# The softmax shift row of the attention: diagonal tiles from GpSimd and one matmul, or four plain fp32 matmuls with the identity

## Chip, cores and metric

One core of one Trainium2 chip runs the whole layer as one program. The metric is device time in microseconds (us) of one execution. The kernel before takes 3342.18 us (median of 3 runs, 3338.41 to 3344.96).

## What is computed

One residual block over 2048 tokens of width 1024. After a combined input projection it has two branches: sparse attention (8 query heads of 64, 2 key heads; an indexer picks up to 256 keys per query) and an mLSTM with a chunkwise scan (4 heads of 128). Both are projected, gated, summed and added to the input, and a mixture of 32 experts follows. The change lies in the softmax of the attention:

```
logits = q k^T * scale                 # per query and head, over the selected keys
logits = where(valid, logits, -1e30)
p      = softmax(logits)               # = exp(logits - max) / sum
y      = p v
```

## The kernel before

The program runs in stages: projection, indexer with top-256 selection (up to about 1182 us of the span), then `attend_and_recur` (to about 1861 us), then output projection, router and experts. The change touches `attend_and_recur` alone.

**Steps.** `STEPS` has 32 entries, one per block of 128 queries n (0 to 15) and key head v (2). Step s handles the 4 query heads of v together (R4 = 4, so 4 x 128 = 512 columns), and has n + 1 units, one for each 128 keys j. There are 272 units in all, numbered f. Each engine runs its own program through these units, in an order written out by hand, with semaphores between engines; `side(f)` puts the work of the mLSTM (16 chunks, one for each 15 units) and of its convolution among them.

**The maximum, ahead of use.** Four steps ahead (AHEAD = 4) TensorE computes ordinary logits, queries on partitions (`logits`, L2214, tile `t_L`, 3 buffers). VectorE adds the mask and takes the maximum (`maximum`, L2464), and at the end of a step `negated` (L2475) writes the negated maxima, 4 numbers per query partition, into `nmx` (`t_neg_max`, ring of 6 steps).

**The shift row.** The exponentials are taken of transposed logits (keys on partitions), where the maximum of each query is a row along the columns. To get that row, GpSimd's `diagonal(s)` (L2128) multiplies the identity by the negated maxima: four 128x128 tiles, `t_diag_max`. GpSimd does it for step s + 4 after the side work of step s. TensorE's `shift_row(s)` (L2222) then multiplies a matrix `t_to_row`, which is 1 in column 64 and 0 elsewhere, with the 512 columns of the four tiles: one fp32r matmul, whose row 64 holds the negated maxima. ScalarE's `shift_row` (L2346) copies rows 64 to 127 into partitions 64 and up of `Q2` (`t_q_shift`).

**A unit.** `logits_t` (L2241, L2242, L2243) adds three matmuls in one buffer of `t_ST` (2 buffers): keys by queries, mask, and a product of 65 partitions whose last partition is a row of ones in `K2` (`t_k_shift`) and the shift row in `Q2`. ScalarE takes the exponential (L2434) and casts its high part (L2417), VectorE computes the low part (L2471), and 4 units later TensorE multiplies both with the values (`values`, L2254, L2255, L2257, into `t_O`). The shift row of step s + 1 uses the same two `t_ST` buffers: on TensorE it stands right behind `logits_t(s, 0)`, on ScalarE its copy stands between the exponential and the cast of unit (s, 0). On TensorE `values`, `logits` of step s + 4 and the side work follow.

**GpSimd's other work.** At the start: identities, masks, `t_to_row`, and rows of ones in `t_k_shift` (L2120, and L2182 after the first four diagonals and the low part of the first values). Per chunk of the mLSTM: L2144, L2150, L2158, L2175 on 128x512 tiles, and a chain of six small operations, L2164 to L2169, that starts when VectorE has `t_m_ss` and ends with `t_m_sc`, for which VectorE's L2566 waits. All of it is in one queue with `diagonal`.

**Plain fp32 matmuls that are there already.** The mLSTM's products (L2281, L2304, L2305, L2311) have operands that are declared fp32 and not fp32r.

Of the kernel before, what the change touches and what calls it, by code (L numbers as in the profile page):

```python
# [8 lines left out]
F32 = mybir.dt.float32  # L9
F32R = mybir.dt.float32r  # L10
# [3 lines left out]
ALU = mybir.AluOpType  # L14
ACT = mybir.ActivationFunctionType
AX = mybir.AxisListType

P = 128
# [7 lines left out]
AH, AKV, AD = 8, 2, 64  # L26
# [84 lines left out]
def identity(nc, pool, tile, sem):  # L111

    nc.gpsimd.memset(tile, 0.0).then_inc(sem, 1)
    pool.wait_ge(sem, 1)
    nc.gpsimd.affine_select(out=tile, in_=tile, compare_op=ALU.not_equal, fill=1.0, base=0,
                            pattern=[[-1, P]], channel_multiplier=1).then_inc(sem, 1)
# [1297 lines left out]
def width(n):  # L1414

    return P * (n + 1)
# [403 lines left out]
def attend_and_recur(pg):  # L1820

    nc, i = pg.nc, pg.i
# [7 lines left out]
    R4, E1, HALO = AH // AKV, MD + 1, CONV - 1  # L1830
    KS_SCALE = MD ** -0.5
    AHEAD, RING = 4, 6
    STEPS = [(n, v) for n in range(NT) for v in range(AKV)]
    FIRST = [sum(n + 1 for n, _ in STEPS[:s]) for s in range(len(STEPS) + 1)]
    FLAT = FIRST[-1]
    at_nm, at_st, at = {0: 0}, {}, 1
# [6 lines left out]
    def parts(n):  # L1843
        return [(a, min(width(n), a + 512)) for a in range(0, width(n), 512)]
# [22 lines left out]
    with ExitStack() as c:  # L1867
        sb = lambda n, s, d=F32: c.enter_context(nc.sbuf_tensor("t_" + n, s, d))
        sem = pg.semaphores(c, "t_")
        idb, mxp = sb("ident_b", [P, P], BF16), sb("max_part", [P, 2, R4, 4])  # L1870
        KS, K2 = sb("k", [P, AKV, SEQ], F32R), sb("k_shift", [P, AKV, SEQ], F32R)
        Q, Q2 = sb("q", [P, 4, AH, P], F32R), sb("q_shift", [P, 4, AH, P], F32R)
# [4 lines left out]
        VR = sb("v", [P, 4, AKV, AD])  # L1877
        VH, VL = sb("v_hi", [P, NT, AKV, AD + 1], F32R), sb("v_lo", [P, NT, AKV, AD], F32R)
        PH, PL = sb("probT_hi", [P, LAG + 1, 512], F32R), sb("probT_lo", [P, LAG - 1, 512], F32R)
        D, ROW = sb("diag_max", [P, RING, R4, P], F32R), sb("to_row", [P, P], F32R)  # L1880
        idf = sb("ident", [P, P])
        junk = sb("junk", [P, 2, 512], BF16)
        nmx = sb("neg_max", [P, RING, R4])
        PT = sb("probT", [P, 4, 512])
        L = c.enter_context(nc.psum_tensor("t_L", [P, 3, 512], F32))
        ST = c.enter_context(nc.psum_tensor("t_ST", [P, 2, 512], F32))
# [23 lines left out]
        setup, idf_ok, idb_ok, row_ok = (sem(n) for n in ("setup", "idf_ok", "idb_ok", "row_ok"))  # L1910
# [2 lines left out]
        q_in = [sem(f"q_in{b}") for b in range(4)]  # L1913
        mk_in = [sem(f"mask_in{b}") for b in range(4)]
        y_st = [sem(f"y_stored{b}") for b in range(2)]
        mk_set, l_ok, mx_ok, nm_ok, d_ok, st_ok, p_ok, ph_ok, pl_ok, pv_ok, ou_ok, vh_ok, vl_ok = (sem(n) for n in (
            "mask_set", "l_ok", "mx_ok", "nm_ok", "d_ok", "st_ok", "p_ok", "p_hi_ok", "p_lo_ok", "pv_ok", "out_ok", "v_hi_ok", "v_lo_ok"))
        g_w, g_ex, g_tr, g_ev, g_dma, own_s = (sem("g_" + n) for n in ("w", "ex", "tr", "ev", "dma", "own"))
        ss_ok, sc_ok, own_g = sem("m_ss_ok"), sem("m_scale_ok"), sem("own_g")
        g_in, c_in, taps = pg.sw_sem("t_g_in"), pg.sw_sem("t_u_in"), sem("u_taps_ok")  # L1920
# [175 lines left out]
        def _(pool):  # L2096
            g = nc.gpsimd
            own, small = Steps(pool, setup), Steps(pool, own_g)
# [4 lines left out]
            pool.dma_start(bf[:, :], i["b_fgate"]).then_inc(g_in, 16)  # L2103
            pool.dma_start(wt[:, :, :], i["w_conv_mlstm"]).then_inc(c_in, 16)
            pool.dma_start(bt[:, :], i["b_conv_mlstm"]).then_inc(c_in, 16)
            identity(nc, pool, idb[:, :], idb_ok)
            identity(nc, pool, idf[:, :], idf_ok)
            pool.wait_ge(idb_ok, 2)
# [6 lines left out]
                own(g.memset(MB[:, n, 0:width(n)], 0.0))  # L2115
                own(g.memset(MB[0:AD, n, width(n) - AD:width(n)], NEG))
            pool.sem_inc(mk_set, 1)
            own(g.memset(ROW[:, :].bitcast(F32), 0.0))
            own(g.memset(ROW[:, AD:AD + 1].bitcast(F32), 1.0))
            own(g.memset(K2[AD:AD + 1, :, 0:512].bitcast(F32), 1.0))  # L2120
            g.memset(VH[:, :, :, AD:AD + 1].bitcast(F32), 1.0).then_inc(row_ok, 1)

            def diagonal(s):
                pool.wait_ge(nm_ok, s + 1)
                if s >= RING:
                    pool.wait_ge(st_ok, at_nm[s - RING] + 1)
                for h in range(R4):
                    last = g.tensor_scalar(D[:, s % RING, h, :], idf[:, :], nmx[:, s % RING, h:h + 1], None, ALU.mult)  # L2128
                last.then_inc(d_ok, 1)

            def values_low(q):
                pool.wait_ge(vh_ok, q + 1)
                g.tensor_tensor(VL[:, 4 * q:4 * q + 4, :, :], VR[:, :, :, :], VH[:, 4 * q:4 * q + 4, :, 0:AD].bitcast(F32), ALU.subtract).then_inc(vl_ok, 1)
# [40 lines left out]
                        pool.wait_ge(yt_ps, k)  # L2174
                    g.tensor_tensor(T2[:, :, :], T1[:, :, :], GN[:, :, :], ALU.mult).then_inc(h_ok, 1)  # L2175
            pool.wait_ge(row_ok, 1)
            for s in range(AHEAD):
                diagonal(s)
            values_low(0)
            pool.wait_ge(vl_ok, 1)  # L2180
            pool.wait_ge(d_ok, AHEAD)
            g.memset(K2[AD:AD + 1, :, 512:SEQ].bitcast(F32), 1.0).then_inc(row_ok, 1)  # L2182
            pool.wait_ge(row_ok, 2)
            own(g.memset(CAUS[:, :], 0.0))
# [7 lines left out]
            for s, (n, v) in enumerate(STEPS):  # L2192
                for j in range(n + 1):
                    side(FIRST[s] + j)
                if s + AHEAD < len(STEPS):
                    diagonal(s + AHEAD)
            for f in range(FLAT, FLAT + 20):
                side(f)

# [1 line left out]
        def _(pe):  # L2201
# [14 lines left out]
            def shift_row(s):  # L2216

                u = at_nm[s]
                pe.wait_ge(d_ok, s + 1)
                if u >= 2:  # L2220
                    pe.wait_ge(p_ok, u - 1)
                nc.tensor.matmul(ST[:, u % 2, :], ROW[:, :], D[:, s % RING, :, :].rearrange("p h n -> p (h n)"),  # L2222
                                 start=True, stop=True).then_inc(st_ok, 1)

            def logits_t(s, j):

# [89 lines left out]
                    made += 1  # L2316
            pe.wait_ge(row_ok, 1)
            pe.wait_ge(idb_ok, 2)
            shift_row(0)
            before = []  # L2320
            for s, (n, v) in enumerate(STEPS):
                x = 0
                for j in range(n + 1):
                    logits_t(s, j)
                    if j == 0 and s + 1 < len(STEPS):
                        shift_row(s + 1)
                    if len(before) == LAG:
                        values(*before.pop(0))
                    before.append((s, j))
                    while x < due(s, j):  # L2330
                        logits(s + AHEAD, x)
                        made, x = made + 1, x + 1
                    side(FIRST[s] + j)
# [6 lines left out]
        def _(act):  # L2340
            a = nc.scalar

            def shift_row(s):
                n, v = STEPS[s]
                act.wait_ge(st_ok, at_nm[s] + 1)
                a.copy(Q2[AD:P, n % 4, v * R4:(v + 1) * R4, :],  # L2346
                       ST[AD:P, at_nm[s] % 2, :].rearrange("p (h n) -> p h n", n=P)).then_inc(p_ok, 1)

            def side(f):
                if f == 1:  # L2350
# [68 lines left out]
            def out(s):  # L2419
                act.wait_ge(pv_ok, FIRST[s + 1])  # L2420
                if s >= 2:
                    act.wait_ge(y_st[s % 2], 48 * (s // 2))
                a.copy(OU[:, s % 2, :, :], O[0:AD + 1, :, :]).then_inc(ou_ok, 1)
            shift_row(0)
            values_high(0)
            for s, (n, v) in enumerate(STEPS):
                for j in range(n + 1):
                    u, f = at_st[s, j], FIRST[s] + j
# [18 lines left out]
        def _(dve):  # L2447
            v_ = nc.vector
            own = Steps(dve, own_s)
# [22 lines left out]

            def negated(s, seen):
                dve.wait_ge(mx_ok, seen)
                v_.tensor_reduce(nmx[:, s % RING, :], mxp[:, s % 2, :, 0:len(parts(STEPS[s][0]))], AX.X, ALU.max, negate=True).then_inc(nm_ok, 1)  # L2475

            def side(f):
                if f == 0:
# [93 lines left out]
            for s in range(AHEAD):  # L2572
                for x in range(LOG[s]):
                    maximum(s, x, seen)
                    seen += 1
                negated(s, seen)
# [20 lines left out]
def build(nc, ins, out):  # L2597
    pg = Prog(nc, ins)
    pg.out = out
    with ExitStack() as c:  # L2600
        h_hi = c.enter_context(nc.sbuf_tensor("h_hi", [P, KT, SEQ], F32R))
        h_lo = c.enter_context(nc.sbuf_tensor("h_lo", [P, KT, SEQ], F32R))
        w_raw = c.enter_context(nc.sbuf_tensor("w_raw", [P, KT, P], F32))
        w_hi = c.enter_context(nc.sbuf_tensor("w_hi", [P, 2, KT, P], F32R))
        w_lo = c.enter_context(nc.sbuf_tensor("w_lo", [P, 2, KT, P], F32R))
        project_head(pg, h_hi, h_lo, w_raw, w_hi, w_lo)
        tail_and_index(pg, h_hi, h_lo, w_raw, w_hi, w_lo)
    attend_and_recur(pg)
    with ExitStack() as c:
        LG, BI = c.enter_context(nc.sbuf_tensor("logits", [P, NT, NG + NE], F32)), c.enter_context(nc.sbuf_tensor("router_bias", [P, 1, NG + NE], F32))  # L2610
        c.enter_context(nc.sbuf_tensor("to_512_bytes", [P, 120], F32))
        merge_and_output(pg, LG, BI)
        route_and_experts(pg, LG, BI)
# [15 lines left out]
```

## Time and profile before

| | |
|---|---|
| runs | 3342.18 us (3338.41 to 3344.96) |
| profiled execution | 3342.22 us, its span 3340.6 us |
| busy: TensorE, VectorE, ScalarE, GpSimd | 88%, 78%, 60%, 17% of the span |
| stage of the change | about 1182 to 1861 us of the span |
| mean granted TensorE clock | 0.95 |

Busy time is summed over instructions of an engine. The end of a matmul is modelled, and matmuls in a stream overlap in the profile, so their pace is read from the distance of their starts. Idle time in a row is that of the engine just before the instruction, with what ended it.

### The profile page before, as it was taken

The page shows a single profiled execution, that of the slowest core. Times are in us where ns is not written, and L with a number is a line of the kernel's source. Part 1 is how long each engine was busy: PE and PEld are TensorE (multiplying, and loading weights), DVE is VectorE, ACT ScalarE, POOL GpSimd, SP SyncE. Part 2 cuts the span into 40 slices and gives each one's busy share as a digit, 9 for nine tenths or more (in the row PEclk, how much of TensorE's full clock was granted, in tenths as well). Part 3 has the DMA queues.
Part 4 walks back from the last instruction along what each step waited for, and adds up shares of the span by engine and source line. Part 5 has one row for each costly group of instructions (what it writes and reads, how often), then busy time and mean ns, then how long its engine had stood idle before and what let it go on. Part 6 is the DMA issues. An engine that isn't in the chain of part 4 may idle for free. (4 is left out here: it accounts for less than half of the span.)

```text
span 3340.6 us, 46369 instructions
## 1 busy us (share of the span) xinstructions
PE 2956.1 (88%) x13280; PEld 2272.7 (68%) x13280; DVE 2595.8 (78%) x3864; ACT 1988.8 (60%) x2851; POOL 566.7 (17%) x720
## 2 busy tenths in 40 slices
PE   7998899899899957889889699997599999999990
PEld 5766768678678735556556477776488888888870
DVE  6577589899989968888885445442899999999985
ACT  5322468577678546667667433331477777777770
POOL 0211110100000053343433100000111111111115
PEclk9999999999999979999999799998799999999995
DMA  3222534332212265566333556653479789667868
GB/s 126 89 70 76 147 96 127 98 122 89 71 60 76 67 151 133 127 111 124 98 61 65 157 183 194 172 158 113 159 281 347 293 296 355 247 244 263 307 247 338
DMA packets 378860, 546.04 MB, mean 163 GB/s; under 512 B 32528, under 2 KB 213440, under 8 KB 378576
## 3 DMA queue, kind: packets, MB, share of 16 engines
q1 hardware_dynamic: 346368, 434.02, 42.4%
q0 software_dynamic: 28448, 100.94, 8.1%
q10 hardware_dynamic: 3888, 9.18, 0.7%
q8 instruction: 76, 1.25, 0.2%
q14 instruction: 80, 0.66, 0.1%
HBM read 510.70 MB, written 138.19 MB: 194 GB/s over the span
## 5 line engine op out<-in xcount | busy, mean ns | idle before, releaser
L915 DVE TENSOR_TENSOR e_w_lo<-e_raw,e_w_hi 128x1024 fp32r<-128x1024 f32 x386 | 446.6, 1217 | 2.8 <-ACT e_w_hi L772 2.8
L1585 PE MATMUL x_ps<-h_hi,w_hi 128*128 128x512 f32 (+1 forms) x992 | 390.6, 394 | 6.1 <-PEq L90 5.0
L1585 PE MATMUL x_ps<-h_lo,w_hi 128*128 128x512 f32 (+1 forms) x992 | 388.8, 392 | 0.0
L1585 PE MATMUL x_ps<-h_hi,w_lo 128*128 128x512 f32 (+1 forms) x992 | 388.3, 391 | 0.0
L772 ACT CAST e_w_hi<-e_raw 128x1024 fp32r<-128x1024 f32 x386 | 377.3, 1054 | 4.8 <-PE e_pG L710 4.5
L1772 DVE TENSOR_SCALAR_CACHE_REDUCE x_relu<-x_score,x_cand 128x1024 uint8<-128x1024 f32 (+3 forms) x217 | 315.6, 1486 | 3.6
L1687 ACT ACTIVATE x_relu<-x_score,x_cand 128x896 int8<-128x896 f32 (+3 forms) x217 | 281.0, 1296 | 59.5 <-DVE x_cand L1779 59.3
L2464 DVE CUSTOM_DVE_ANT_0 t_junk<-t_L,t_mask 128x512 bf16<-128x512 f32 (+3 forms) x320 | 186.1, 604 | 83.4 <-PE t_L L2214 81.8
L710 PE MATMUL e_pG<-e_w_hi,e_x_hi 128*128 128x512 f32 x768 | 246.7, 402 | 3.6 <-DVE e_x_lo L910 2.4
L2434 ACT ACTIVATE t_probT<-t_ST 128x512 f32<-128x512 f32 x272 | 161.4, 593 | 136.6 <-PE t_ST L2243 123.2
L710 PE MATMUL e_pG<-e_w_lo,e_x_hi 128*128 128x512 f32 x768 | 242.6, 397 | 0.0
L710 PE MATMUL e_pG<-e_w_hi,e_x_lo 128*128 128x512 f32 x768 | 242.1, 396 | 0.0
L2471 DVE TENSOR_TENSOR t_probT_lo<-t_probT,t_probT_hi 128x512 fp32r<-128x512 f32 x272 | 208.6, 772 | 31.0 <-PE t_O L2257 29.6
L927 DVE TENSOR_TENSOR e_w_lo<-e_raw,e_w_hi 128x1024 fp32r<-128x1024 f32 x192 | 222.4, 1220 | 11.8 <-ACT e_w_hi L785 11.8
L1585 PEld LDWEIGHTS x_ps<-h_hi,w_hi 128*128 128x128 f32 (+1 forms) x992 | 185.3, 187 | 48.2 <-issue 5.4
L1585 PEld LDWEIGHTS x_ps<-h_hi,w_lo 128*128 128x128 f32 (+1 forms) x992 | 185.4, 187 | 42.4
L1585 PEld LDWEIGHTS x_ps<-h_lo,w_hi 128*128 128x128 f32 (+1 forms) x992 | 185.5, 187 | 38.1
L785 ACT CAST e_w_hi<-e_raw 128x1024 fp32r<-128x1024 f32 x192 | 187.5, 1061 | 0.0
L1664 ACT ACTIVATE x_relu<-x_z 128x896 f32<-128x896 f32 (+5 forms) x176 | 141.4, 818 | 65.6 <-DVE x_score L1739 28.9
L2417 ACT CAST t_probT_hi<-t_probT 128x512 fp32r<-128x512 f32 x272 | 168.7, 620 | 8.4
L710 PEld LDWEIGHTS e_pG<-e_w_lo,e_x_hi 128*128 128x128 f32 x768 | 145.3, 189 | 34.8
L710 PEld LDWEIGHTS e_pG<-e_w_hi,e_x_lo 128*128 128x128 f32 x768 | 145.1, 189 | 35.0
(422 smaller groups left out, 6804.3 us busy)
## 6 DMA issues: line engine op xcount, KB each, us to landing
e_raw<-in_w_exp_gate SPq DMA_DIRECT2D x392, 256.0 KB
e_raw<-in_w_exp_up SPq DMA_DIRECT2D x392, 256.0 KB
e_raw<-in_w_exp_down SPq DMA_DIRECT2D x192, 512.0 KB
projT<-x_out SPq DMA_DIRECT2D x120, 256.0 KB, 3.0
slot_out<-e_y POOLq DMA_DIRECT2D x48, 512.0 KB
w_raw<-in_w_in SPq DMA_DIRECT2D x40, 512.0 KB, 5.2
o_gate<-projT SPq DMA_DIRECT2D x32, 512.0 KB
slot_out<-x_zeros SPq DMA_DIRECT2D x31, 512.0 KB
```

The costliest lines, as they stand in the source:

```text
L710: last = nc.tensor.matmul(psG[:, q, :], x[:, k, :], w[:, k, q * DE:(q + 1) * DE], start=(k == 0 and r == 0), stop=(k == KT - 1 and r == 2))
L772: nc.scalar.copy(w_hi[:, u, :], raw[:, u, :]).then_inc(gh, 1)
L785: nc.scalar.copy(w_hi[:, KT + k, :], raw[:, KT + k, :]).then_inc(dh, 1)
L915: nc.vector.tensor_tensor(w_lo[:, u, :], raw[:, u, :], w_hi[:, u, :].bitcast(F32), ALU.subtract).then_inc(gl, 1)
L927: nc.vector.tensor_tensor(w_lo[:, KT + k, :], raw[:, KT + k, :], w_hi[:, KT + k, :].bitcast(F32), ALU.subtract).then_inc(dl, 1)
L1585: last = nc.tensor.matmul(ps[0:w, u % 4, :], wt[:, m % 2, kk, 0:w], ht[:, kk, q * 512:(q + 1) * 512], start=(kk == 0 and s == 0), stop=(kk ...
L1687: nc.scalar.activation(unused[j][:, 0:width(n)], S[:, j, 0:width(n)], ACT.Sign, bias=cand[:, j:j + 1].bitcast(F32), accum_out=cnt[:, j:j + ...
L1772: last = v.tensor_scalar(unused[j][:, 0:width(n)], S[:, j, 0:width(n)], cand[:, j:j + 1].bitcast(F32), 0.0, ALU.is_ge, ALU.add, accum_out= ...
L2417: a.copy(PH[:, f % (LAG + 1), :], PT[:, f % 4, :]).then_inc(ph_ok, 1)
L2434: a.activation(PT[:, f % 4, :], ST[:, u % 2, :], ACT.Exp).then_inc(p_ok, 1)
L2464: v_.tensor_tensor_reduce(junk[:, seen % 2, 0:hi - lo], L[:, seen % 3, 0:hi - lo], MB[:, n % 4, lo:hi], 1.0, -3e38, ALU.add, ALU.max, mxp[ ...
L2471: v_.tensor_tensor(PL[:, f % (LAG - 1), :], PT[:, f % 4, :], PH[:, f % (LAG + 1), :].bitcast(F32), ALU.subtract).then_inc(pl_ok, 1)
```

## The change

`diagonal`, its tiles `D`, and the matrix `ROW` are gone, and with them the semaphore `d_ok`. `nmx` becomes a tile of 65 columns for each ring slot and head: columns 0 to 63 are set to zero once by GpSimd, column 64 is what `negated` writes. `shift_row` on TensorE is four plain fp32 matmuls, one per head, with the 65-column tile as the stationary operand and the fp32 identity as the moving one; their output is 65 partitions, row 64 of which is the row wanted. TensorE waits for VectorE's `nm_ok` directly. VectorE's `negated` has a wait more, for the shift row of six steps before. ScalarE copies one partition instead of 64.

```diff
-        D, ROW = sb("diag_max", [P, RING, R4, P], F32R), sb("to_row", [P, P], F32R)
-        nmx = sb("neg_max", [P, RING, R4])
+        nmx = sb("neg_max", [P, RING, R4, AD + 1])
 ...
+            g.memset(nmx[:, :, :, 0:AD], 0.0).then_inc(nm_set, 1)
             identity(nc, pool, idb[:, :], idb_ok)
 ...
-            own(g.memset(ROW[:, :].bitcast(F32), 0.0))
-            own(g.memset(ROW[:, AD:AD + 1].bitcast(F32), 1.0))
 ...
-            def diagonal(s):
-                pool.wait_ge(nm_ok, s + 1)
-                if s >= RING:
-                    pool.wait_ge(st_ok, at_nm[s - RING] + 1)
-                for h in range(R4):
-                    last = g.tensor_scalar(D[:, s % RING, h, :], idf[:, :], nmx[:, s % RING, h:h + 1], None, ALU.mult)
-                last.then_inc(d_ok, 1)
 ...
-            for s in range(AHEAD):
-                diagonal(s)
             values_low(0)
             pool.wait_ge(vl_ok, 1)
-            pool.wait_ge(d_ok, AHEAD)
 ...
-                if s + AHEAD < len(STEPS):
-                    diagonal(s + AHEAD)
 ...
-                pe.wait_ge(d_ok, s + 1)
+                pe.wait_ge(nm_ok, s + 1)
                 if u >= 2:
                     pe.wait_ge(p_ok, u - 1)
-                nc.tensor.matmul(ST[:, u % 2, :], ROW[:, :], D[:, s % RING, :, :].rearrange("p h n -> p (h n)"),
-                                 start=True, stop=True).then_inc(st_ok, 1)
+                for h in range(R4):
+                    last = nc.tensor.matmul(ST[0:AD + 1, u % 2, h * P:(h + 1) * P], nmx[:, s % RING, h, :], idf[:, :], start=True, stop=True)
+                last.then_inc(st_ok, 1)
 ...
+            pe.wait_ge(idf_ok, 2)
+            pe.wait_ge(nm_set, 1)
             shift_row(0)
 ...
-                a.copy(Q2[AD:P, n % 4, v * R4:(v + 1) * R4, :],
-                       ST[AD:P, at_nm[s] % 2, :].rearrange("p (h n) -> p h n", n=P)).then_inc(p_ok, 1)
+                a.copy(Q2[AD:AD + 1, n % 4, v * R4:(v + 1) * R4, :],
+                       ST[AD:AD + 1, at_nm[s] % 2, :].rearrange("p (h n) -> p h n", n=P)).then_inc(p_ok, 1)
 ...
                 dve.wait_ge(mx_ok, seen)
-                v_.tensor_reduce(nmx[:, s % RING, :], mxp[:, s % 2, :, 0:len(parts(STEPS[s][0]))], AX.X, ALU.max, negate=True).then_inc(nm_ok, 1)
+                if s >= RING:
+                    dve.wait_ge(st_ok, at_nm[s - RING] + 1)
+                v_.tensor_reduce(nmx[:, s % RING, :, AD], mxp[:, s % 2, :, 0:len(parts(STEPS[s][0]))], AX.X, ALU.max, negate=True).then_inc(nm_ok, 1)
```

## Rows read from the trace of the kernel before

**Rows 1.** Busy time by stretch: stretch, its us, busy us by engine, PEclk, DMA, GB/s.
```profile
1201.00:1212.00 11.00, 7.97 (x19) 4.88 (x20) 7.84 (x27) 8.02 (x13) 10.67 (x19) 0.60 1.13 253
1212.00:1297.00 85.00, 64.84 (x239) 39.24 (x238) 79.43 (x212) 57.83 (x99) 33.49 (x39) 0.86 0.51 122
1304.00:1745.00 441.00, 392.95 (x1862) 260.11 (x1862) 375.12 (x844) 302.55 (x551) 171.66 (x195) 0.96 0.50 108
1745.00:1800.00 55.00, 52.86 (x270) 34.61 (x270) 32.36 (x49) 42.77 (x80) 20.08 (x24) 1.00 0.39 71
```

**Rows 2.** Waits from 1304 to 1745 us: who waited for whom, total us, times, longest.
```profile
ACT t_probT L2434 <- PE t_ST L2243: 91.6, 80, 3.5
DVE t_junk L2464 <- PE t_L L2214: 51.2, 48, 7.3
...
PE t_ST L2241 <- ACT t_probT L2434: 14.7, 6, 6.8
...
DVE t_m_T L2566 <- POOL t_m_sc L2169: 9.4, 8, 2.6
```

**Rows 3.** All that writes or reads `t_diag_max`: duration ns min/median/max, starts; then who waited.
```profile
L2128 POOL TENSOR_SCALAR t_diag_max<-t_ident,t_neg_max x128: 592/613/1503, 1197.6 to 1749.2; 128x128 fp32r<-128x128 f32 x128
L2222 PE MATMUL t_ST<-t_diag_max,t_to_row x32: 392/396/628, 1201.7 to 1798.9; 128*128 128x512 f32 x32
...
  ACT t_q_shift L2346: 28.1, 1
```

**Rows 4.** Timeline of TensorE around one shift row: start us, us, instruction.
```profile
1505.06 0.39 PE L2222 MATMUL t_ST<-t_diag_max,t_to_row 128*128 128x512 f32 x1
1505.29 0.39 PE L2254 MATMUL t_O<-t_probT_hi,t_v_hi 128*65 128x512 f32 x1
```

**Rows 5.** Timeline of TensorE, first and last of 8 pairs of plain fp32 matmuls.
```profile
1511.63 0.39 PE L2304 MATMUL t_B<-t_m_CN,t_m_QW 128*128 128x129 f32 x2
...
1513.19 0.39 PE L2305 MATMUL t_B<-t_m_VO,t_m_PT 128*128 128x129 f32 x2
```

**Rows 6.** Timeline of ScalarE: the exponential ahead of the copy of that shift row.
```profile
1505.26 0.60 ACT L2434 ACTIVATE t_probT<-t_ST 128x512 f32<-128x512 f32 x1 [0.68 <-PE t_ST L2243]
```

**Rows 7.** Timeline of the stage's start, all engines.
```profile
1205.53 0.56 DVE L2464 CUSTOM_DVE_ANT_0 t_junk<-t_L,t_mask 128x384 bf16<-128x384 f32 x1 [2.98 <-PE t_L L2214]
...
1207.94 0.63 PE L2222 MATMUL t_ST<-t_diag_max,t_to_row 128*128 128x512 f32 x1
...
1208.17 2.65 POOL L2182 MEMSET t_k_shift<- 1x3072 f32 x1
...
1208.37 1.16 PE L2214 MATMUL t_L<-t_k,t_q 128*128 128x384 f32 x3
```

**Rows 8.** Timeline of VectorE, then of TensorE, from 1208 us.
```profile
1208.22 0.28 DVE L2481 SCALAR_TENSOR_TENSOR t_g_l<-t_g_F 64x128 f32<-64x128 f32 x1
1208.54 2.36 DVE L2482 TENSOR_SCALAR t_g_F<-t_g_F 64x128 f32<-64x128 f32 x1
...
1211.78 0.44 PE L2214 MATMUL t_L<-t_k,t_q 128*128 128x384 f32 x1 [2.25 <-DVE t_max_part L2464]
```

**Rows 9.** Timeline of GpSimd: a memset of 516 columns, and the first diagonals.
```profile
1211.71 0.53 POOL L2190 MEMSET t_m_CN<- 128x516 f32 x1
...
1197.65 3.52 POOL L2128 TENSOR_SCALAR t_diag_max<-t_ident,t_neg_max 128x128 fp32r<-128x128 f32 x6 [7.58 <-DVE t_neg_max L2475]
```

**Rows 10.** Timeline around one chain of GpSimd's small operations.
```profile
1482.80 2.10 POOL L2128 TENSOR_SCALAR t_diag_max<-t_ident,t_neg_max 128x128 fp32r<-128x128 f32 x3
...
1484.95 1.75 DVE L2471 TENSOR_TENSOR t_probT_lo<-t_probT,t_probT_hi 128x512 fp32r<-128x512 f32 x1
1486.12 1.48 POOL L2164 TENSOR_TENSOR t_m_rec<-t_m_den,t_m_powers 128x4 f32<-128x4 f32 x1
...
1491.46 0.69 DVE L2566 TENSOR_TENSOR t_m_T<-t_m_N,t_m_sc 128x512 f32<-128x512 f32 x1 [1.51 <-POOL t_m_sc L2169]
```

**Rows 11.** Costliest groups, 1180 to 1900 us: busy us, mean ns, then idle before.
```profile
L2471 DVE TENSOR_TENSOR t_probT_lo<-t_probT,t_probT_hi 128x512 fp32r<-128x512 f32 x272 | 208.6, 772 | 31.0 <-PE t_O L2257 29.6 <-ACT t_probT_hi L2417 1.4
```

More of the change, by code:

```diff
@@ L1915, in attend_and_recur @@
         y_st = [sem(f"y_stored{b}") for b in range(2)]
-        mk_set, l_ok, mx_ok, nm_ok, d_ok, st_ok, p_ok, ph_ok, pl_ok, pv_ok, ou_ok, vh_ok, vl_ok = (sem(n) for n in (
-            "mask_set", "l_ok", "mx_ok", "nm_ok", "d_ok", "st_ok", "p_ok", "p_hi_ok", "p_lo_ok", "pv_ok", "out_ok", "v_hi_ok", "v_lo_ok"))
+        mk_set, l_ok, mx_ok, nm_ok, nm_set, st_ok, p_ok, ph_ok, pl_ok, pv_ok, ou_ok, vh_ok, vl_ok = (sem(n) for n in (
+            "mask_set", "l_ok", "mx_ok", "nm_ok", "nm_set", "st_ok", "p_ok", "p_hi_ok", "p_lo_ok", "pv_ok", "out_ok", "v_hi_ok", "v_lo_ok"))
         g_w, g_ex, g_tr, g_ev, g_dma, own_s = (sem("g_" + n) for n in ("w", "ex", "tr", "ev", "dma", "own"))
```

## The prediction

> **What bounds the kernel now.** The change lies in one stage, so I read that stage and not the page's shares. The first view is busy time by stretch [rows 1]. From 1212 to 1297 us VectorE is busy 79.4 of 85 us and TensorE 64.8: VectorE sets the pace. From 1304 to 1745 us, which holds 18 of the 32 shift rows, TensorE is busy 393 of 441 us, VectorE 375, ScalarE 303, GpSimd 172: two engines near the bound, neither alone. From 1745 to 1800 us the maxima are done, VectorE falls to 32 of 55 us, TensorE has 52.9: TensorE alone. The second view is the waits of the long stretch [rows 2]: VectorE waited 51.2 us for ordinary logits and ScalarE 91.6 us for transposed ones, both from TensorE, so most of VectorE's 66 idle us (441 - 375) are TensorE's doing. TensorE in turn has 48 idle us and waits for exponentials (14.7) and others. GpSimd appears once as one that others wait for, 9.4 us of VectorE before L2566. The third view is the tile that goes: nobody waits for GpSimd's diagonals, since they are made four steps ahead. In its rows only the very first copy waited for a shift row, 28.1 us at the stage's start [rows 3].
>
> So the change takes work from an engine that nobody waits for and gives work to one that others often wait for. What counts is how much it gives, and what share of that reaches the end.
>
> **Price of one shift row on TensorE.** Now: start at 1505.06, the next matmul at 1505.29, so 0.23 us in the stream; its own 0.39 is latency and overlaps [rows 4]. After: four plain fp32 products of 128 columns. The mLSTM has the same kind, 128x129: eight products show as x2 each, two instructions for one product. First starts at 1511.63, eighth at 1513.19: 1.56 us for seven, 0.223 us a product [rows 5]. Four: 0.89 us. The stationary operand has 65 columns in place of 128, which can only make its load shorter; the load is not the bound there or here, I take no gain. Per row +0.66 us, at full clock. If each shift row had to refill or drain the stream around it, at most one instruction's latency (0.39) comes on top; if the four products ran in one pass each, all four together would take the 0.23 us that 512 columns take now, and the addition would be 0. I take 0.66: it is the nearest kind. 32 rows: 21 us.
>
> At the stage's start the granted clock is low (0.60 on average from 1201 to 1212) [rows 1], and a shift row takes 0.43 us (1207.94 to 1208.37) [rows 7], 1.87 times as long. There three rows cost 3 more: 0.66 x 1.87 = 1.23 us each.
>
> **What of it reaches the end, stretch by stretch.** (The profiled execution took 3342.22 us for a span of 3340.6; the median of the runs is 3342.18, so one sum serves for both.)
> - Start, three rows. Row 0 stands ahead of the first copy (that 28.1 us wait), row 1 ahead of logits for which VectorE sits 2.98 us [rows 7]: both count in full, 2 x 1.23 = +2.5. Behind row 2 TensorE waits 2.25 us for VectorE [rows 8], which hides it.
> - 1212 to 1297 us, nine rows. VectorE has 93%, TensorE 20 idle us. A share of a sixth: 9 x 0.66 / 6 = +1.0.
> - 1304 to 1745 us, 18 rows, 11.9 us in all. TensorE's 48 idle us are over twice that, but a delay is only hidden where TensorE's next wait is for something that its own delay doesn't push back. With both engines near 85 to 89% and VectorE's idle time made by TensorE, I take half: +5.9. Bounds 0 and 11.9.
> - 1745 us on, two rows, TensorE has 96%: 0.9 of 1.3, +1.2.
> - ScalarE. The exponential of unit (s, 0) takes 0.60 us and starts when `logits_t` ends [rows 6]; the shift row now ends 0.23 us after that, under this cover. After, it takes 0.89, so the copy comes 0.3 us late, 32 times: 9.6 us. ScalarE has 138 idle us of 441, and the late cast feeds `values` four units on. A sixth: +1.6. Bounds 0 and 9.6.
>
> Sum of costs: 2.5 + 1.0 + 5.9 + 1.2 + 1.6 = 12.2 us.
>
> **What it gives back.**
> - GpSimd's queue. A block of four diagonals takes 2.4 us at the median of 613 ns, up to 1503 ns for one [rows 3]. Where it stands ahead of the chain L2164 to L2169 it delays it: diagonals until 1484.9, then the chain from 1486.12, then VectorE's L2566 at 1491.46 after 1.51 us of waiting [rows 10]. All such waits from 1304 to 1745 are 9.4 us [rows 2]. The others come from the chain's own length. I take half as the diagonals', 4.7, and half of that felt: -2.4. Bounds 0 and 9.4.
> - The row of ones. The memset L2182 (2.65 us, from 1208.17) runs beside VectorE's L2482, which takes 2.36 us where L2481 on as many elements takes 0.28 [rows 7, 8], and TensorE waits 2.25 us for VectorE just then. Without the four diagonals and their waits ahead of it the memset comes about as early as the first values allow, before these operations, which the dearer shift rows push back by 2.5 us. Then VectorE gets 2.1 us back: -1.9 with something for a rest of overlap. Bounds 0 and 2.3.
> - GpSimd's new memset: 24 x 64 = 1536 columns, three times the 516 that take 0.53 us, so an estimate of 1.6 us, in the setup, where GpSimd later idles 7.58 us before the first diagonal [rows 9]. The two memsets of `to_row` go. Nothing.
> - VectorE's new wait, on a shift row six steps old, is over long before; behind it stand only the maxima of the next step. `negated` writes four numbers as before. TensorE's waits for the identity and for `nm_set` are for work of the setup. ScalarE's copy has 512 columns either way. Together nothing; if the wait costs VectorE an issue slot, under 0.1 us each, at most 3 us.
>
> **Sum:** 12.2 - 2.4 - 1.9 = +7.9 us: 3350 us.
>
> **A rule against this.** L2471, with two inputs in SBUF, has a mean of 772 ns [rows 11], and one beside GpSimd's L2150, which ran just before the L2164 of the rows, took 1.75 us [rows 10]: two-input work on GpSimd can hold VectorE up, and both L2471 and L2150 stay. The Trainium skill ("SBUF — State Buffer", section "Who interferes with whom") says that a VectorE instruction with two SBUF inputs contends with a GpSimd instruction that reads SBUF, and that the one that comes second is fully blocked. The diagonals read SBUF; by the rule taking them out would free VectorE, and the sum would turn negative. The durations of the diagonals, 592 ns at least and 1503 at most [rows 3], say that here it is GpSimd that is stretched. What VectorE could gain is the second rival's first term.
>
> **The rivals.**
> 1. *Hidden.* TensorE's idle time takes nearly all: of the 18 rows a fifth counts (+2.4), the nine rows +0.5, ScalarE nothing; with start +2.5, end +1.2, relief -2.4 and -1.9: +2.3, 3344.5 us. For it: 48 idle us against 11.9. Against: VectorE's 51.2 us of waiting for TensorE.
> 2. *VectorE freed* (the other side: faster). The diagonals hold VectorE. Its long L2471, 772 ns against the 0.69 us of undisturbed two-input work as L2566 [rows 10, 11], are 272 x 0.08 = 22 us too much; if the diagonals made two thirds of it, VectorE gets 15 us, and with half of that felt and GpSimd's chain freed (-4.7), the start's -1.9, and the whole 12.2 of cost: -1.9 us; with TensorE's cost hidden as in rival 1 (2.4 + 0.5 + 2.5 + 1.2 = 6.6 instead of 12.2) it is 6.6 - 7.5 - 4.7 - 1.9 = -7.5, 3335 us, which is the time of this rival. It decides where VectorE paces: it needs at least 10 of the 22 us to be the diagonals' and TensorE's cost hidden. Against: the stretched diagonals.
> 3. *Carried in full.* Every row's 0.66 counts: 3 x 1.23 + 29 x 0.66 = 22.8, ScalarE's part 1.6, relief -4.3: +20, 3362 us. For it: in the last stretch TensorE leaves 2 us idle of 55. Against: 1212 to 1297.
> 4. *Not what it says:* the four products run in one pass each, like fp32r. Then 4 x 128 columns cost what one matmul of 512 does, and only the relief is left: -4, 3338 us. Against: x2 in rows 5 for operands declared in the same way.
>
> **Chances.** Forecast (3347 to 3357) 0.42, hidden 0.31, freed 0.11, in full 0.12, not what it says 0.04. What this kernel's measurement can tell from no change is about 0.2%, 6.7 us: 3335.5 to 3348.9. Slower by more: the forecast but for its low end (0.37) and all of the full case, 0.49. Within: the forecast's low end (0.05), most of hidden (0.28) and of the last rival (0.03), 0.36. Faster by more: the freed case (0.11) and the tails of hidden and of the last (0.04), 0.15. I predict 3350 us, range 3338 to 3364 us, which leaves out most of the freed case and the far end of the full one. Cases of both signs don't hold most of the chance, so one range stands.
>
> **What the profile after would show.** Price: the new shift row with x256 matmul instructions of about 0.27 us in TensorE's list, the next matmul's start 0.89 us after the first one's. Share: TensorE's idle time in the long stretch smaller by less than its new work, and the stage's end later by 6 to 10 us. ScalarE: its copy waiting for the shift row some 30 times, about 0.3 us each. Relief: L2566's waits near half of before; L2482 at about 0.3 us. Wrong if the stage ends earlier, if L2471's mean falls by 50 ns or more (rival 2), if the products come x128 (rival 4), or if the starts lie further apart than 0.12 us within the row, as a stream with gaps around each product would.

## The result, and the profile after

The changed kernel takes 3345.38 us in the median of 20 runs (3339.46 to 3351.2), the kernel before 3338.36 on the same chip; the ratio is 1.0022 [1.0015, 1.0029], 7.3 us more. The forecast was 3350 us, 7.9 more than the 3342.18 that the kernel before showed then. The total is near; two of its terms were not, and they cancelled. What follows takes them one by one.

First the new tile: all that writes or reads `t_neg_max` (duration ns min/median/max, starts, forms), then who waited for it. It stands where [rows 3] stood.

```profile
L2208 PEld LDWEIGHTS t_ST<-t_ident,t_neg_max x256: 133/138/235, 1200.1 to 1805.8; 128*65 128x65 f32 x128
L2208 PE MATMUL t_ST<-t_ident,t_neg_max x256: 270/273/421, 1200.3 to 1805.9; 128*65 128x128 f32 x128
...
L2105 POOL MEMSET t_neg_max<- x1: 1397/1397/1397, 1184.7 to 1184.7; 128x1536 f32 x1
...
  ACT t_q_shift L2334: 36.7, 20
```

256 instructions for 128 products: two for one, as read from [rows 5]. ScalarE's copy waited for the row 20 times, 36.7 us; the first wait is 28.97 of them, as it was 28.1 in [rows 3], so 7.7 us are new.

The timeline of the stage's start, for [rows 7, 8]: start us, us, instruction.

```profile
1204.84 2.65 POOL L2169 MEMSET t_k_shift<- 1x3072 f32 x1
...
1209.10 1.09 PE L2208 MATMUL t_ST<-t_ident,t_neg_max 128*65 128x128 f32 x8
1209.94 0.77 PE L2199 MATMUL t_L<-t_k,t_q 128*128 128x384 f32 x3
...
1211.99 1.04 PE L2208 MATMUL t_ST<-t_ident,t_neg_max 128*65 128x128 f32 x8
1212.79 0.71 PE L2199 MATMUL t_L<-t_k,t_q 128*128 128x512 f32 x2
...
1209.42 0.22 DVE L2472 TENSOR_SCALAR t_g_F<-t_g_F 64x128 f32<-64x128 f32 x1
```

The row of ones is written from 1204.84, 3.3 us earlier, no longer beside VectorE's operation on `t_g_F`, which takes 0.22 us where it took 2.36. A shift row takes 0.80 us at full clock (1211.99 to 1212.79), as it does in the long stretch, and 0.84 just before it; the forecast had 0.89.

Busy time by stretch, for [rows 1] (stretch, its us, busy us of PE, PEld, DVE, ACT, POOL, then PEclk, DMA share, GB/s):

```profile
1212.00:1297.00 85.00, 65.58 (x297) 43.65 (x296) 78.29 (x208) 59.27 (x101) 1.64 (x2) 0.92 0.47 119
1304.00:1745.00 441.00, 398.77 (x1958) 271.60 (x1959) 368.91 (x835) 297.54 (x540) 110.12 (x119) 0.95 0.52 108
1745.00:1800.00 55.00, 53.28 (x281) 35.57 (x280) 34.02 (x53) 42.64 (x81) 15.67 (x18) 1.00 0.35 71
```

And the waits from 1304 to 1745 us, for [rows 2]:

```profile
ACT t_probT L2422 <- PE t_ST L2229: 98.3, 84, 3.6
DVE t_junk L2452 <- PE t_L L2199: 60.8, 56, 7.5
...
DVE t_m_T L2556 <- POOL t_m_sc L2159: 4.8, 5, 1.2
ACT t_q_shift L2334 <- PE t_ST L2208: 4.0, 12, 1.1
```

In the long stretch GpSimd's work falls from 172 to 110 us and TensorE's rises from 393 to 399. VectorE waits 9.6 us more for TensorE's ordinary logits. Its waits for GpSimd's `t_m_sc` fall from 9.4 to 4.8 us. These rows look like the prediction's steps. Whether the freed GpSimd gave time back can't be read from them: a wait that got shorter is not a stage that got shorter.

A second view, which is worked out from the timelines: the length of the stage, from the first ordinary logits to the last `values` matmul. It is 663.7 us before and 671.0 after in the profiled executions; a second profile of each gave 663.7 and 667.1.

### The profile page after: what moved, and what is told of

Same layout as the page of the kernel before. It is cut to its first block and busy times, and to the rows that moved or that the text cites. A ratio compares the mean times of both kernels' runs of the same rounds, so it can differ in the third digit from the quotient of the medians.

```text
span 3343.0 us, 46688 instructions
## 1 busy us (share of the span) xinstructions
PE 2971.9 (89%) x13504; PEld 2295.3 (69%) x13504; DVE 2592.9 (78%) x3864; ACT 1990.7 (60%) x2851; POOL 463.1 (14%) x591
```

## The experiments

The theory at the outset was the prediction's: the row costs about 12 us and GpSimd's relief gives back about 4. The rival: the relief gives nothing, or is a loss. All runs below are five rounds each, and each ratio is against the kernel before in the same rounds (3336.8 to 3337.9 us); differences in us below are ratios times 3337. In what was expected, "after" is the changed kernel.

**The price of the row.** `nmx` and a copy of the identity are declared in the rounded type, so a product is one instruction; no diagonals.

```
-        nmx = sb("neg_max", [P, RING, R4, AD + 1])
+        nmx = sb("neg_max", [P, RING, R4, AD + 1], F32R)
-  nc.tensor.matmul(..., nmx[:, s % RING, h, :], idf[:, :], start=True, stop=True)
+  nc.tensor.matmul(..., nmx[:, s % RING, h, :], idr[:, :], start=True, stop=True)
```

> The changed kernel with the 65-column tile and the identity in fp32r, so that the four products of a shift row should be one instruction each instead of two. All else as in the changed kernel: GpSimd makes no diagonals. Share theory (the change = TensorE's dearer rows, about half of which reaches the end, less about 4 us given back by GpSimd's queue and the start): the row costs 0.23 to 0.45 us instead of 0.89, nearly all of TensorE's addition is gone, the relief stays: -4 us against the kernel before, -2 to -6. Rival 'the removal of the diagonals frees nothing': 0, and all of the change's +7 is TensorE's: 0 to +2 us. Rival 'VectorE was held by the diagonals': -10 us or more.

Measured: 3343.0 us, 1.0015 [1.0006, 1.0023]. The instructions came as meant (tile rows of `t_neg_max`, this kernel):

```profile
L2209 PE MATMUL t_ST<-t_ident_r,t_neg_max x128: 220/223/314, 1202.5 to 1806.5; 128*65 128x128 f32 x128
```

And in the timeline of TensorE, with what follows the row:

```profile
1508.83 0.40 PE L2209 MATMUL t_ST<-t_ident_r,t_neg_max 128*65 128x128 f32 x4
1509.07 0.39 PE L2241 MATMUL t_O<-t_probT_hi,t_v_hi 128*65 128x512 f32 x1
```

The row takes 0.24 us, where the single matmul of before took 0.23 [rows 4]. So this kernel is the change without its price, only with its relief, and it is 5 us slower than before.

The same with the transpose operation in place of the four products:

```
-  nc.tensor.matmul(ST[...], nmx[:, s % RING, h, :], idf[:, :], start=True, stop=True)
+  nc.tensor.transpose(ST[...], nmx[:, s % RING, h, :], idf[:, :])
```

> The changed kernel with four TensorE transposes of the 65-column tile in place of the four plain fp32 products: one instruction each, at 0.11 us from start to start as the mLSTM's transposes have it, so 0.45 us a row, 0.22 more than before the change. Share theory: 32 x 0.22 = 7 us of work, half of it felt, less 4: about -1 us against the kernel before (-4 to +2). If every microsecond of TensorE counted: +3. If TensorE's work counted for nothing and something else in the change made the +7: +7 here as well.

Measured: 3344.46 us, 1.0017 [1.0008, 1.0026]. There are 128 instructions of 272 ns, and the matmul after a row starts 0.36 us behind it (1500.26 to 1500.62), a price between the two. No gain here either.

**The row's price doubled.** The four products are issued twice.

```
-                for h in range(R4):
+                for h in [*range(R4), *range(R4)]:
```

> The changed kernel with the four products of every shift row issued twice (the same values written twice to the same place): another 0.89 us a row at full clock and 1.7 in the first three, 31 us in all. Share theory: half of it is felt, +15 us above the changed kernel, so about +22 against the kernel before (+17 to +28). Carried in full: +31 above the changed kernel, +38. Hidden: less than +5 above it. The stage from 1745 us on, where the changed kernel lost nothing in its last two rows, should grow by 2 x 0.9 us if TensorE sets its pace, and by nothing if another engine or a wait does.

Measured: 3354.12 us, 1.0048 [1.0035, 1.0061]: 16 us over before, 9 over after (1.0022). The added work is 32 x 0.89 = 28.5 us at full clock, so about a third of it reaches the end. The intervals leave about 5 us either way on the 9.

**GpSimd's diagonals kept.** The changed kernel, and GpSimd still makes the diagonals, into slots that nobody reads. VectorE's `negated` waits for the diagonals of six steps before.

```
+            def diagonal(s):
+                pool.wait_ge(nm_ok, s + 1)
+                ...
+                    last = g.tensor_scalar(D[:, s % 2, h, :], idf[:, :], nmx[:, s % RING, h, AD:AD + 1], None, ALU.mult)
```

> The changed kernel with GpSimd still making the four diagonal tiles of each step, at the old places in its queue, into two slots that nobody reads; VectorE's negated waits for the diagonals of six steps before. It undoes the relief alone. Share theory: +4 us above the changed kernel (+2 to +6), half of it at the start (the memset of ones comes late again and holds up VectorE's L2482), half at the waits of VectorE for the chain that ends in t_m_sc. Rival 'frees nothing': 0. Rival 'VectorE was held': +10 or more, with the mean of t_probT_lo rising.

Measured: 3341.43 us, 1.0010 [1.0001, 1.0019]. Work of 100 us was added to GpSimd, and the kernel is 4 us faster than after (1.0022). The relief seems to have the other sign. The two intervals overlap and it was seen once, so it was tried from the other side, and the controls repeated in the same rounds: the cheap row with the diagonals kept, and before, after and the cheap row once more.

> The shift row from four fp32r products of the 65-column tile (as in e1_fp32r), but GpSimd still makes the diagonals, which nobody reads. What is left of the change is its form, without the dearer row and without the relief. The first four runs: with cheap products the stage's units without a half-clock stretch are as long as before, yet the kernel is 5 us slower; in one profile of it the half-clock stretches take 97 us of the stage instead of 79. Theory 'clock': TensorE's idle time decides where its clock falls, and the places where it falls move with small shifts of the schedule; with GpSimd's pace restored this kernel comes back to the kernel before within 2 us (+2 to -2), with about 79 us at half clock. Rival 'form': the four small products, VectorE's strided write or wait cost something no unit shows; then +5 us as e1_fp32r. Rival 'relief' (diagonals cost what I said): +4 above e1_fp32r, +9.

> The kernel before once more, as a kernel of its own: what two sets of runs of one and the same program differ by, and whether a second profile has the half-clock stretches of TensorE at the same places. If they are a property of the program: the same 79 us in the stage within 7, and the stage's length within 1 us of 663.7. If they fall by chance: some other sum, by 10 us and more, and the stage differs by about a third of that. Time ratio 1.0000, interval within 0.0010.

> The changed kernel once more. Time +7 us (+5 to +9). If the half-clock stretches belong to the program: 76 us in the stage again and a stage of 671 us. If they fall by chance: another sum and a stage between 667 and 675 us, while the units without such a stretch again come to +4 us against the kernel before.

> The kernel of e1_fp32r once more. If half-clock stretches fall by chance, its 97 us were bad luck of one profile: a sum near 80 and a time near the kernel before, 0 to -3 us. If they belong to the program: 97 us again, a stage of 670 us, +5 us again.

Measured:

| kernel | us | ratio |
|---|---|---|
| cheap row, diagonals kept | 3336.12 | 1.0001 [0.9993, 1.001] |
| before again | 3337.11 | 0.9999 [0.9991, 1.0008] |
| after again | 3342.33 | 1.0022 [1.0012, 1.0032] |
| cheap row, no diagonals, again | 3342.75 | 1.0018 [1.0009, 1.0026] |

The cheap row with the diagonals kept does what before does, in time too. From there, one thing at a time. Diagonals taken out: +0.14 and +0.17% with the cheap row, +0.12% with the row of after: 4 to 6 us. The row made dearer by 0.56 us, 18 us in all: +0.09% with the diagonals kept, +0.04 to +0.07% without, so 1 to 3 us, as small as the intervals.

**Where it goes.** To see why an idle GpSimd costs time, I set each of the 272 exponentials of two profiles beside each other, numbered as the units are, and looked at where one falls back. It does so in steps: with the cheap row, 35 of the 271 distances between exponentials differ by over 0.3 us with and without the diagonals, most of them before unit 100, and from unit 200 on the two run alike. One place where the kernel without diagonals falls back has no shift row in it. Before (timelines of GpSimd, VectorE and TensorE; the bracket is the idle time ahead and its releaser):

```profile
1417.96 3.09 POOL L2128 TENSOR_SCALAR t_diag_max<-t_ident,t_neg_max 128x128 fp32r<-128x128 f32 x4
1421.02 1.47 POOL L2175 TENSOR_TENSOR t_m_T<-t_m_T,t_m_gain 128x512 f32<-128x512 f32 x1
...
1419.23 0.76 DVE L2471 TENSOR_TENSOR t_probT_lo<-t_probT,t_probT_hi 128x512 fp32r<-128x512 f32 x1
1420.53 0.83 DVE L2471 TENSOR_TENSOR t_probT_lo<-t_probT,t_probT_hi 128x512 fp32r<-128x512 f32 x1
...
1418.82 0.40 PE L2255 MATMUL t_O<-t_probT_hi,t_v_lo 128*64 128x512 f32 x1
1420.05 0.44 PE L2257 MATMUL t_O<-t_probT_lo,t_v_hi 128*65 128x512 f32 x1 [0.83 <-DVE t_probT_lo L2471]
...
1421.96 0.41 PE L2254 MATMUL t_O<-t_probT_hi,t_v_hi 128*65 128x512 f32 x1
1422.21 0.39 PE L2255 MATMUL t_O<-t_probT_hi,t_v_lo 128*64 128x512 f32 x1
...
1426.34 0.58 PE L2243 MATMUL t_ST<-t_q_shift,t_k_shift 65*128 65x512 f32 x1
```

And after, the same instructions:

```profile
1418.24 1.28 POOL L2165 TENSOR_TENSOR t_m_T<-t_m_T,t_m_gain 128x512 f32<-128x512 f32 x1 [0.81 <-DVE t_m_T L2556]
1419.48 1.72 POOL L2134 TENSOR_TENSOR t_m_QW<-t_m_X,t_m_WI 128x512 f32<-128x512 f32 x1
...
1418.69 1.38 DVE L2459 TENSOR_TENSOR t_probT_lo<-t_probT,t_probT_hi 128x512 fp32r<-128x512 f32 x1
1420.60 1.15 DVE L2459 TENSOR_TENSOR t_probT_lo<-t_probT,t_probT_hi 128x512 fp32r<-128x512 f32 x1
...
1418.27 0.40 PE L2241 MATMUL t_O<-t_probT_hi,t_v_lo 128*64 128x512 f32 x1
1420.12 0.45 PE L2243 MATMUL t_O<-t_probT_lo,t_v_hi 128*65 128x512 f32 x1 [1.45 <-DVE t_probT_lo L2459]
...
1422.57 0.63 PE L2240 MATMUL t_O<-t_probT_hi,t_v_hi 128*65 128x512 f32 x1
1423.00 0.63 PE L2241 MATMUL t_O<-t_probT_hi,t_v_lo 128*64 128x512 f32 x1
...
1427.67 0.58 PE L2229 MATMUL t_ST<-t_q_shift,t_k_shift 65*128 65x512 f32 x1
```

Before, GpSimd has four diagonals between its last small operation and the product of `t_m_T` with `t_m_gain`, so that product starts at 1421.02, when VectorE's two `t_probT_lo` are mostly past. After, no diagonals stand between: the product starts at 1418.24, and a `t_probT_lo` at 1418.69 runs beside it for 1.38 us in place of 0.76. TensorE waits 1.45 us for it, in place of 0.83. Then its matmuls follow at 0.43 us, not 0.24 (1422.57 to 1423.00, against 1421.96 to 1422.21): the granted clock has gone to the lower of its two levels, 1.2 GHz of 2.4. It is the first of the last three numbers in these rows of busy time by stretch, before and then after:

```profile
1420.00:1427.00 7.00, 6.67 (x34) 4.39 (x35) 7.00 (x19) 4.18 (x8) 4.19 (x4) 1.00 0.94 246
...
1419.00:1427.00 8.00, 6.72 (x26) 4.36 (x27) 7.71 (x18) 4.54 (x8) 2.20 (x2) 0.79 0.88 224
```

From the `t_v_lo` matmul at the top to the `t_q_shift` matmul at the end it is 7.52 us before (1418.82 to 1426.34) and 9.40 after (1418.27 to 1427.67). The diagonals themselves, beside the same VectorE work, left it at 0.76 us. Here they were a spacer.

How much of the 4 to 6 us is this? The diagonals stand straight ahead of that product in 3 of the 16 chunks, the first, third and seventh (this is the third); in the other 13 it waits for `t_m_T` with and without them. In the eight units from the product on, these three chunks lose 4.3 us in the changed kernel against the one with the diagonals kept, of 3.4 net from unit 40 on, so they carry that pair. With the cheap row they lose 3.2 us of 6.6, about half. The largest other step there is 2.5 us at units 193 to 200, where TensorE is at the lower clock from 1716.5 to 1723.3 us without the diagonals and not with them; what brings it about was not tested. In sums over the stage nothing of this shows: the mean of `t_probT_lo` is 772 ns before and 770 with the cheap row and no diagonals, and TensorE's weight loads wait for it 21.5 us before and 19.7 in that kernel (its row stands further below):

```profile
PEld t_O L2257 <- DVE t_probT_lo L2471: 21.5, 22, 3.2
```

The Trainium skill ("SBUF — State Buffer", section "Who interferes with whom") says that a VectorE instruction with two SBUF inputs and a GpSimd instruction that reads SBUF lock each other out. For GpSimd's products with two inputs these rows agree, 1.38 us against 0.69; for the diagonals, they show VectorE hardly touched and GpSimd stretched [rows 3].

**The theory tested by one wait.** If it is the place of that product, holding it until VectorE's running `t_probT_lo` is done should do what the diagonals did, without them. The cheap row with no diagonals, and:

```
+                    pool.wait_ge(pl_ok, min(f - 1, FLAT))
                     g.tensor_tensor(T2[:, :, :], T1[:, :, :], GN[:, :, :], ALU.mult).then_inc(h_ok, 1)
```

With it, the same wait ahead of all four of GpSimd's products with two inputs (`QW`, `AR`, `CN`, `T2`); the wait before `T2` in the changed kernel; and the four waits in the kernel before.

> e1_fp32r (cheap products, no diagonals) with one wait more on GpSimd: L2175's counterpart, the product T1 x gain into T2 that comes right behind VectorE's t_m_T, waits until VectorE has finished the next low part (t_probT_lo). Without the diagonals GpSimd reaches this two-input operation 3 us sooner and starts it 0.05 to 0.1 us after its input is there, just ahead of a t_probT_lo, which then takes 1.39 us in place of 0.77 in the profile (unit 75), TensorE idles 1.43 us in place of 0.85, and its clock falls to half a little later. Theory 'spacer' (the diagonals kept two-input work of GpSimd off VectorE's low parts, and their removal costs +5 to +6 us by this and by the clock that falls behind it): nearly all of it comes back, 0 against the kernel before (-3 to +2), half-clock stretches in the stage back from 97 to 100 us to about 80. Rival 'clock by chance of the schedule': the half-clock time is some other number, 65 to 100, and the gain has no relation to the low parts. Rival 'one place is not enough' (t_m_QW follows and collides as well): half of it, +2 to +3.

> e1_fp32r with that wait ahead of all four two-input operations of GpSimd on 128x512 tiles (t_m_QW, t_m_AR, t_m_CN, t_m_T). In the kernel before, VectorE's low parts and convolution taps are stretched by 28 us in all beside such operations. If each starts behind a low part, most of that goes: VectorE gains up to 20 us, half of it felt, and the kernel beats the one before: -5 us (-2 to -10). Rival: the waits only move the operations ahead of the convolution's taps, which have two SBUF inputs too, or hold up VectorE's wait for t_m_sc: 0 to +3.

> The changed kernel with the one wait of e6_wait_t2. The changed kernel is +7 us, of which by the pairs so far about +4 to +5 is the diagonals' absence and +2 to +3 the dearer row. Theory 'spacer': about +3 is left (+1 to +5). If the dearer row were the whole +7: +7.

> The kernel before with the four waits of e7_wait_all and nothing else: the diagonals and the single fp32r matmul stay. If the collisions of GpSimd's two-input work with VectorE's cost this kernel time too, it gains, -3 us (-1 to -6), and less than e7_wait_all, since the diagonals already keep some apart and now stand in front of the waiting operations. If it is 0 or slower, the cost lay in the one place that the diagonals cover.

| kernel | us | ratio |
|---|---|---|
| cheap row, wait before `T2` | 3332.02 | 0.9983 [0.9971, 0.9995] |
| cheap row, waits before all four | 3346.2 | 1.0027 [1.0018, 1.0037] |
| after, wait before `T2` | 3340.67 | 1.0005 [0.9995, 1.0016] |
| before, waits before all four | 3354.85 | 1.0047 [1.0034, 1.0061] |

The one wait takes off 0.32 to 0.35% with the cheap row (1.0015 and 1.0018 to 0.9983), twice what the diagonals did there, and 0.17% in the changed kernel (1.0022 to 1.0005). The first is 5.7 us faster than the kernel before: it beats both, and it is more than the theory had expected (0, from -3 to +2). The wait acts in more places than the diagonals did: with it GpSimd idles at least 2.1 us before the product in all 16 chunks. The same wait in the kernel before, with its diagonals, was not run, so the runs don't tell how much of the gain is what the diagonals gave and how much is the wait's own. Between the two kernels with the wait stands the row's price once more, here 7 of its 18 us. Around the same place its timelines show:

```profile
1408.06 0.20 POOL L2160 TENSOR_TENSOR t_m_sc<-t_m_rec,t_m_rs 128x4 f32<-128x4 f32 x1
1410.36 1.29 POOL L2167 TENSOR_TENSOR t_m_T<-t_m_T,t_m_gain 128x512 f32<-128x512 f32 x1 [2.10 <-DVE t_probT_lo L2462]
1411.61 1.75 POOL L2135 TENSOR_TENSOR t_m_QW<-t_m_X,t_m_WI 128x512 f32<-128x512 f32 x1
...
1409.51 0.69 DVE L2462 TENSOR_TENSOR t_probT_lo<-t_probT,t_probT_hi 128x512 fp32r<-128x512 f32 x1
1410.72 1.48 DVE L2462 TENSOR_TENSOR t_probT_lo<-t_probT,t_probT_hi 128x512 fp32r<-128x512 f32 x1
```

GpSimd idles 2.10 us and the `t_probT_lo` that came out at 1.38 is 0.69 again; the next one, beside both products, still takes 1.48. So the wait moves the meeting rather than ends it, and what it moves it to costs less. The stage is 654.4 us long in this profile, against 670.0 without the wait and 663.7 before; TensorE spends 66 us of it at the lower clock, against 97 and 79. The profiled execution, at 3325.96 us, lies 6 us below its kernel's median, so the 15.6 us between the two stages overstate the gain; the ratios put it at 11. An estimate: 31 us less at half the clock are worth up to 15 us to a TensorE that never waits. So the shorter waits and the clock behind them come together, and these runs don't part them.

The four waits are a miss in both kernels, 9 and 16 us over the kernel before where a gain of 5 and 3 was expected, and say where the limit lies. The waits from 1212 to 1862 us, in the cheap row without waits:

```profile
PEld t_O L2244 <- DVE t_probT_lo L2461: 19.7, 20, 3.2
...
DVE t_m_T L2558 <- POOL t_m_sc L2160: 15.9, 10, 2.6
```

and with all four:

```profile
DVE t_m_T L2562 <- POOL t_m_sc L2163: 34.9, 16, 4.4
...
PEld t_O L2248 <- DVE t_probT_lo L2465: 30.0, 24, 3.8
```

`AR` and `CN` stand ahead of the chain of small operations in GpSimd's queue; held back, they make `t_m_sc` late, VectorE waits for it in all 16 chunks (34.9 us, not 15.9), and TensorE's weight loads wait longer for VectorE (30.0 us, not 19.7). That a late chain costs time, as the prediction has it, is so; only the diagonals' place in the queue gave back more than it cost. Whether a wait ahead of `QW` alone would gain more was not tried.

## Why the prediction was right in its total, and where it was wrong

- *Price of a row, +0.66 us.* Right in kind (x256, two instructions a product) and near in size: 0.80 us a row at full clock where 0.89 stood, so +0.56, and 18 us for 32 rows.
- *Share that reaches the end.* Too high. 10.6 of 22.8 us were to be felt, about a half, and 1.6 through ScalarE. Measured: 1 to 3 us of 18 with and without the diagonals, 7 of 18 beside the wait, 9 of 28.5 for the doubled row. The last two have some 5 us of uncertainty either way and don't exclude a half by themselves; the first does. The step that failed is "I take half" for the 18 rows of the long stretch: with the diagonals kept, the dear row against the cheap one, the exponential behind the row comes 0.25 to 0.65 us later in 7 of the 23 steps from the ninth on, and in 12 it doesn't move. What is the row's own and what the clock's, these runs don't separate, for the row also fills TensorE's time: in the profiles TensorE was at the lower clock for 52 us of the stage with the doubled row, 76 and 66 in the two of after, 97 and 101 with the cheap row and no diagonals; with the diagonals kept, 63 with the dear row and 86 with the cheap one.
- *From 1745 us on, +1.2.* Wrong: nothing. From the exponential of unit 210, with which the last four steps begin, to the last one it is 111.3 us before and after, and 111.9 with the row doubled. "TensorE has 96%" [rows 1] overstated it. A matmul is written as 0.39 us long and the next starts 0.23 us after it [rows 4], so busy time there counts latency, and there was room for the row.
- *Start, +2.5, and row of ones, -1.9.* Together +0.6. Of the second term the cause went as forecast (2.36 us became 0.22). Of the sum: the thirteenth exponential comes 50.7 us after the stage's first matmul in both profiles of before, and 52.6 and 48.6 in the two of after. These two differ by 3.8 us over the stage, all of it in its first 50 us, so a term of this size is below what one execution can tell.
- *ScalarE, 9.6 us of late copies.* 7.7 us in 19 waits, 4.0 in 12 of them in the long stretch. Their share was not measured apart.
- *GpSimd's queue, -2.4.* The wait for `t_m_sc` was halved, as forecast (9.4 to 4.8 us). The sign of what follows was wrong. Taking the diagonals out costs 4 to 6 us. Where the queue moves up, a product with two inputs moves up with it, and its three places show 4.3 us of that in one pair and 3.2 in the other; for the rest the cause stays open. The prediction had its finger on the row, L2471 at 1.75 us beside L2150 [rows 10], and on the rule; it asked only what the work that goes had cost, and not what stays would now meet.
- *Rivals.* Not what it says: out, by x256. VectorE freed: out. L2471's counterpart has a mean of 771 ns after, 772 before [rows 11]. Hidden: for the row it had the better share (a fifth), but it too gave 4.3 us back for GpSimd, and so its +2.3 us is further from the measured 7.3 than 7.9 is.

The chance of slower, 0.49, and the range came out near the measurement, by a sum of +12.2 and -4.3 where the runs give about +1 to +3 and +4 to +6. That the total came out is luck: a share taken too high stood in for a relief that was a loss.

## What to carry to other kernels

Before work is taken off an engine that nobody waits for, list what its queue holds next and what that will run beside: here 100 us of idle-looking GpSimd work kept a two-input product away from VectorE's in three chunks, and taking it out cost 4 to 6 us of the 7.3, about half of it or more there. Where two engines hold each other up, one semaphore wait that places the costly meeting is worth trying alone (5.7 us under the kernel before here), and only on the product with nothing urgent behind it. Of a busy share near 100% ask first how far apart the starts are.

## What the runs showed of the hardware that was not expected

- Durations of the same `t_probT_lo`: 0.69 us alone, 0.76 beside GpSimd's diagonals, 1.38 and 1.15 beside its products with two inputs, 1.48 beside two of them in turn. The diagonals stretch instead (592 to 1503 ns, [rows 3]).
- A GpSimd memset, which reads nothing, held one VectorE operation on 64x128 elements for 2.36 us [rows 8]; with the memset earlier it takes 0.22.
- With more TensorE work its granted clock was higher: the time at the lower level was 97 and 101 us with the cheap row, 76 and 66 with the dear one and 52 with it doubled, and 28.5 us of added work cost 9. The kernels differ in their schedules as well, so that the work is the cause is not shown. Just before a fall the engine had idled, as above, where it waited 1.45 us for a `t_probT_lo`; which idle stretch makes it fall and which doesn't stays open.
